# Regrouping the three products of each weight tile in the feed-forward ups, and in one down

## What was changed

The table `UP_GROUPS` sends the units after the opening of networks 0 to 3 through a new `in_groups`: networks 0 and 2 in groups of two weight tiles (h0 h1 l0 l1 w0 w1, h2 h3 ...), networks 1 and 3 in groups of four (h0 to h3, l0 to l3, w0 to w3, h4 ...). Network 2 joins `DOWN_IN_PAIRS`. Networks 4 and 5 stay, and so do network 3's down, all openings, first units and closings.

```diff
-DOWN_IN_PAIRS = (0, 1, 4, 5)
+DOWN_IN_PAIRS = (0, 1, 2, 4, 5)
+UP_GROUPS = {0: 2, 1: 4, 2: 2, 3: 4}
...
+            def in_groups(cw, src_hi, src_lo, size):
+
+                def body(u, slot, i, j, r):
+                    pe.wait_ge(w_lo_ready, u + 1)
+                    for g in range(0, KD, size):
+                        for c in "hlw":
+                            for k in range(g, g + size):
+                                ins = one(c, ps[:, slot % BANKS, 0:cw.stop - cw.start], *tile(u, k), src_hi[:, k, cw], src_lo[:, k, cw],
+                                          c == "h" and k == 0, c == "w" and k == KD - 1)
+                    ins.then_inc(unit_done, 1)
+                return body
...
-                    if f == 5 and i == n_units:
+                    if f in UP_GROUPS:
+                        in_groups(cw, src_hi, src_lo, UP_GROUPS[f])(u, u % BANKS, i, i // 2, i % BANKS)
+                    elif f == 5 and i == n_units:
                         by_parts(cw, src_hi, src_lo)(u, u % BANKS, i, i // 2, i % BANKS)
```

## The computation

```python
def conv_ffn(x, w_up, conv_w, conv_b, w_down):          # networks 0 and 1
    h = x @ w_up                                        # 1024 -> 2 * 2816
    ...                                                 # a three-tap convolution over the tokens
    u, g = jnp.split(h, 2, axis=-1)
    return ((u * jax.nn.gelu(g)) @ w_down).astype(x.dtype)

def swiglu(x, wg, wu, wd):                              # networks 2 to 5
    return (jax.nn.silu(x @ wg) * (x @ wu)) @ wd
```

## Where the time went without the edit

| | |
|---|---|
| median of 3 runs | 1751.46 us (1750.99 to 1752.07) |
| the profiled execution's own time | 1751.65 us |
| its span, first to last instruction | 1749.8 us |
| TensorE matmul (PE) | 99% of the span, 14090 matmuls |
| TensorE weight load (PEld) | 97%, 14090 loads |
| VectorE (DVE) | 65% |
| ScalarE (ACT) | 55% |

### Profiler output for the unedited kernel

The page is one execution under the profiler, slowest core; times in us unless marked ns, Lnnn a source line. Parts: engine busy times, 40 slices in busy tenths (PEclk is TensorE's granted clock), DMA queues, the critical chain, the costliest instruction groups (busy, mean ns, idle before and its releaser), DMA issues.

```text
span 1749.8 us, 32846 instructions
## 1 busy us (share of the span) xinstructions
PE 1736.4 (99%) x14090; PEld 1704.5 (97%) x14090; DVE 1143.1 (65%) x1847; ACT 953.9 (55%) x1521; POOL 124.5 (7%) x127
## 2 busy tenths in 40 slices
PE   9999999999999999999999999999999999999998
PEld 9989999998899999999999999999999999999998
DVE  7776998575789875855547765554656556765544
ACT  7665776465467664744434454444454444764443
POOL 1002000110020002000010020002000002020003
PEclk9999999999999999999999999999999999999999
DMA  6434555545445555455554545554455554245552
GB/s 238 139 103 165 173 191 184 192 169 169 138 169 193 186 190 181 170 180 172 177 169 157 169 161 177 177 173 169 158 175 168 191 186 164 97 170 191 186 188 97
DMA packets 85056, 297.74 MB, mean 170 GB/s; under 512 B 10512, under 2 KB 13456, under 8 KB 84912
## 3 DMA queue, kind: packets, MB, share of 16 engines
q1 hardware_dynamic: 84032, 294.72, 49.8%
q10 hardware_dynamic: 880, 0.93, 0.2%
HBM read 294.57 MB, written 1.05 MB: 169 GB/s over the span
## 4 chain that ended last, share of the span: by engine, by line
PE 93%; DVE 4%; ACT 1%; POOL 1%; DMA 1%; issue 0%; SPq 0%; DVEq 0%; POOLq 0%
PE ps L1523 24%; PE ps L1522 24%; PE ps L1524 23%; PE ps L1528 11%; PE ps L1574 2%; PE ps L1569 2%; PE ps L1570 2%; PE ps L1595 1%; DVE w_lo L951 1%; PE ps L1863 1%; DMA raw<-stream 1%; DVE y L1012 1%; POOL acc L912 0%; PE ps L1538 0%; PE ps L1883 0%
## 5 line engine op out<-in xcount | busy, mean ns | idle before, releaser
L951 DVE TENSOR_TENSOR w_lo<-raw,w_hi 128x1024 fp32r<-128x1024 f32 x557 | 688.1, 1243 | 329.9 <-ACT w_hi L451 211.7
L451 ACT ACTIVATE w_hi<-raw 128x1024 fp32r<-128x1024 f32 x557 | 580.4, 1051 | 168.2 <-DMA raw<-stream 146.4
L1522 PE MATMUL ps<-a_hi,w_hi 128*128 128x256 f32 (+1 forms) x2080 | 588.9, 283 | 0.0
L1523 PE MATMUL ps<-a_lo,w_hi 128*128 128x256 f32 (+1 forms) x2080 | 587.2, 282 | 0.0
L1524 PE MATMUL ps<-a_hi,w_lo 128*128 128x256 f32 (+1 forms) x2080 | 583.9, 281 | 0.0
L1524 PEld LDWEIGHTS ps<-a_hi,w_lo 128*128 128x128 f32 x2080 | 392.1, 188 | 0.0
L1522 PEld LDWEIGHTS ps<-a_hi,w_hi 128*128 128x128 f32 x2080 | 391.0, 188 | 0.8 <-DVE w_lo L951 0.2
L1523 PEld LDWEIGHTS ps<-a_lo,w_hi 128*128 128x128 f32 x2080 | 390.5, 188 | 0.5
L1522 PE MATMUL ps<-h_hi,w_hi 128*128 128x256 f32 (+1 forms) x800 | 228.7, 286 | 0.2 <-DVE y L967 0.2
L1523 PE MATMUL ps<-h_lo,w_hi 128*128 128x256 f32 (+1 forms) x800 | 227.3, 284 | 0.0
L1524 PE MATMUL ps<-h_hi,w_lo 128*128 128x256 f32 (+1 forms) x800 | 226.8, 283 | 0.0
(11 more groups left out here) (282 smaller groups left out, 2368.4 us busy)
## 6 DMA issues: line engine op xcount, KB each, us to landing
raw<-stream SPq DMA_DIRECT2D x557, 512.0 KB, 3.4
x<-xT SPq DMA_DIRECT2D x2, 512.0 KB, 5.0
out<-x SPq DMA_DIRECT2D x7, 128.0 KB, 1.8
work<-pT ACTq DMA_DIRECT2D x2, 256.0 KB, 3.0
par<-params SPq DMA_DIRECT2D x1, 283.5 KB, 11.3
tmp<-causal ACTq DMA_DIRECT2D x1, 208.0 KB, 2.4
con<-consts SPq DMA_DIRECT2D x1, 194.5 KB, 9.3
tmp<-pos SPq DMA_DIRECT2D x1, 128.0 KB, 9.2
```

The lines of the kernel that those rows point to most:

```text
L451: nc.scalar.activation(w_hi[:, u % SLOTS, :], raw[:, u % SLOTS, :], ACT.Copy).then_inc(w_hi_ready, 1)
L951: nc.vector.tensor_tensor(w_lo[:, u % SLOTS, :], raw[:, u % SLOTS, :], w_hi[:, u % SLOTS, :].bitcast(F32), ALU.subtract).then_inc(w_lo_rea ...
L1522: nc.tensor.matmul(dst, wh, xh, start=first, stop=False, skip_group_check=True)
L1523: nc.tensor.matmul(dst, wh, xl, start=False, stop=False, skip_group_check=True)
```

## Timing with the edit

The kernel needs nearly the same time, 0.18% more.

The changed kernel takes 1755.37 us (median of 10 runs, 1754.24 to 1756.39) against 1752.04 us (10 runs, 1750.82 to 1752.57) for the kernel before on the same chips: a ratio of 1.0018, 95% interval 1.0009 to 1.0026. That is 3.3 us, just short of the 3.5 us that I had called the least that can be told from no change; the interval leaves out 1.

The account below looks back on a forecast made before the run. TensorE was taken as the bound, through the pitch between matmul starts. Terms +0.9 + 0.8 + 0.5 + 0.5 + 0 = +2.7 us on 1751.65 gave 1754.35, stated as 1754.2 us; the 8-in-10 range was 1748.5 to 1758.0.

Parts of the forecast that it names:

- TensorE's pitch is the only thing the change can move: Whole kernel: matmuls in flight 99% of the span, no waits before them, so regrouping can move only the distance between starts.
- Network 0, +0.9 us from the down in pairs: Network 0's up, groups of two, 984 matmuls: 117.59 ns as in the paired down, +0.9 ns each, bounds 0 and +1.6 us.
- Network 1, +0.8 us from the unit by parts: Network 1's up, groups of four, 984 matmuls: 117.5 ns as in network 5's unit by parts, bounds 0 and +1.6 us.
- Network 2, +0.5 us: Network 2's up, groups of two at 272 columns, 1008 matmuls: +0.5 ns each, bounds 0 and +1.6 us.
- Network 3, +0.5 us: Network 3's up, groups of four at 272 columns, 984 matmuls: +0.5 us, bounds 0 and +1.6 us.
- Network 2's down, nothing: Network 2's down put in pairs, 384 matmuls: taken as 0, between −0.05 and +0.35 us.
- The sum: Four ups and network 2's down: +2.7 us on 4344 moved matmuls, bounds −0.05 and +6.7 us.
- The picture behind it: Pairs in the downs: 118.3 ns just after the h tiles change, 116.7 once at rest; in an up tiles change every group.
- Rival 1: Changed ups: grouped orders settle, pitch stays 116.7 and 125.0 ns, 1751.5 us; chance 0.17 for within 1 us of before.
- rival 3: Changed ups run below 116.7 ns: 0.9 ns less gives 1747.9 us, 1.7 ns less 1744.8 us; chance 0.15.
- Rival 2: All four changed ups pay 118.3 ns, +1.6 ns: +6.3 us, 1757.8 us; chance 0.27 for losses above 3.5 us.
- The rule of the pages: All matmuls: N/2.4 + 2.5 ns, giving 109.2 and 115.8 ns with no order term, so no change, 1751.5 us.

## Afterwards

### Why the prediction was right, step by step

The forecast was 1754.2 us and +2.7 us against the profiled execution before; measured were 1755.37 and +3.3 us.

- *TensorE's pitch is the only thing the change can move.* Right: 0.0 us idle in the groups after, the same loads, and VectorE and ScalarE busy as before.
- *Network 0, +0.9 us from the down in pairs.* From first to last start of its up 124.60 instead of 123.79 us, +0.81; the count of 938 was the one named.
- *Network 1, +0.8 us from the unit by parts.* 124.87 instead of 123.80, +1.07.
- *Network 2, +0.5 us.* 132.51 instead of 131.96, +0.55.
- *Network 3, +0.5 us.* 132.84 instead of 132.03, +0.81. This is the term that was most mis-sized. I had taken 272 columns as milder on the ground that the two 272-column orders in the trace were only 0.14 ns apart, where at 256 columns downs and ups are 0.9 apart. That compared unlike things: network 2's down went three at a time, the downs of 256 columns go in pairs. The runs give up to 1.12 ns there (126.12 against 125.00). Network 1 came out 0.27 us above its term, the other large part of the difference.
- *Network 2's down, nothing.* 66.03 instead of 66.00 us; 66.04 in the run that has it without the ups.
- *The sum.* +3.27 us from these spans, between the forecast and its upper end; the four changed ups are 0.8 to 1.1 ns slower at 256 columns and 0.5 to 0.8 at 272.
- *The picture behind it*, that an order is at rest while its tiles repeat and pays when they change, was the weak part. The pitch is not a rest value plus a price for each change of tiles: falling tiles one at a time cost 1.7 ns in network 0, orders within one tile cost the same 1.7, and pairs 0.8. What I read as settling in the earlier trace rows is not borne out by the trace of before itself. The next unit of that down also begins with a new pair of h tiles and then reads it again, and its two stretches are alike:

```profile
314.65 0.40 PE L1528 MATMUL ps<-h_hi,w_hi 128*128 128x256 f32 x2
...
316.06 0.28 PE L1528 MATMUL ps<-h_hi,w_hi 128*128 128x256 f32 x1
```

  From 313.23 us on that is 1412 and 1413 ns by the starts in ns, against 1422 and 1400 in the unit of the earlier trace rows. The numbers held since the two grouped orders of the trace lie close to the values that the new ones have; that part was luck.
- *Rival 1* (pitch unchanged) and *rival 3* (faster) fell with the counts. The short stretch at 115.0 ns was no sign of a faster order: no up of the twelve experiments has a median unit below 116.67 ns at 256 columns or 125.00 at 272. *Rival 2*, 118.3 ns, is a real level, but of other orders, not of these.
- *The rule of the pages.* The formula that I took from the Trainium skill, "TensorE: Matmul & The Clock Gate", section "Back-to-back issue gap", is meant there for an isolated matmul. For a sustained stream of weight loads and matmuls the same section gives about 81 ns at 128 columns and 131 ns at 512, which the prediction should have named. Neither has a term for the order, nor for where the streamed tile lies. Here the traces decide: with `a_lo` 64 bytes lower and the order unchanged, networks 4 and 5 ran 1.1 ns a matmul slower. At 256 columns the measured 116.67 ns lie between the section's two figures; at 512 columns the trace of before has 48 matmuls in a row, from 392.86 us on, at 232.8 ns, which does not agree with 131.

### What to carry to other kernels

When matmuls are in flight all the time, look at the distance between starts, unit by unit, not at busy time: differences of 1 ns are clean and repeatable there, and 4000 matmuls make them 3 to 4 us. Before regrouping fp32 products, compare the pitch of each order that the kernel already has, and treat the placement of the streamed buffers as part of the order; regrouping without placing them again is a blind move. Where one order shows the same value over four networks and nothing in the trace stays below it, expect to gain nothing by leaving it and to lose in most cases: of the other orders of activation tiles that were run at its placement, none was faster, and only tiles 7 to 0 and 0 3 6 1 4 7 2 5 at 272 columns cost nothing.

### What the runs showed of the hardware

- At full clock a matmul of 256 columns here has steady pitches of 116.67, 117.50, 117.79, 118.04 or 118.33 ns, and one of 272 columns 125.00, 125.54, 125.83 or 126.12, by the order of the streamed tiles and the place of `a_lo`, and in some cases by what ran ahead. Three cases don't repeat one value but cycle from unit to unit: groups of four with `a_lo` 64 bytes lower through 117.33, 117.58 and 117.83, parts with falling tiles through 118.25, 118.42 and 119.46 at 256 columns and between 126.0 and 126.25 at 272.
- Moving `a_lo` by 64 bytes took the unchanged order from 116.67 to 117.79 ns; by 256 bytes it left it at 116.67, and by 128 bytes too, except in network 4 ahead of the spreading of the decay (117.8). Since with other weight tiles 117.79 is also a pitch of this order with `a_lo` in its old place, a direct effect of the addresses and one by way of the choice between two pitches are not told apart. The tiles are 1088 bytes apart, so their starts cycle modulo 256 bytes; that this modulus is the one that counts fits network 5 under all three shifts and fails for network 0 in groups of two under the shift by 256. It is not proved.
- The order of the weight tiles changed nothing in five of six ups (one of them used one tile eight times), and at 256 columns whether two matmuls that follow each other share a weight tile changed nothing (118.33 ns with and without). In the sixth up, tiles 0 3 6 1 4 7 2 5 ran at 117.79 ns straight behind the opening and at 116.67 behind a unit by parts.
- Groups of two ran at 117.50 or 117.79 ns with the same order and buffers, and the old activation order with other weight tiles at 116.67 or 117.79, each value kept for stretches of many units. Network 4 changed over at the spreading of the decay. What picks the value stays open, and so does what happens inside TensorE or SBUF to make the pitch depend on the starts.
